# Feed-forward layers of a two-block transformer: the second up projection takes high and low token parts as one 512-column moving side

**Trace summary.** The page is one execution under the profiler, slowest core; times in us unless marked ns, Lnnn a source line. Parts: engine busy times, 40 slices in busy tenths (PEclk is TensorE's granted clock), DMA queues, the critical chain, the costliest instruction groups (busy, mean ns, idle before and its releaser), DMA issues. The chain is left out here.

```text
span 3750.0 us, 57282 instructions
## 1 busy us (share of the span) xinstructions
PE 3580.1 (95%) x21401; PEld 3132.0 (84%) x21401; DVE 2722.3 (73%) x5302; ACT 1700.5 (45%) x2737; POOL 770.7 (21%) x732
## 2 busy tenths in 40 slices
PE   8997999998999989999999999999988999999998
PEld 8875888877888768988899999999975998888887
DVE  5664666665663776888888778888666888888887
ACT  4455445445553465455223233232335654555554
POOL 0001000000010203566344423333110560110010
PEclk9999999999999999999999999999999999999999
DMA  7555656565542113337888878888531457777785
GB/s 268 190 204 226 242 189 221 185 230 198 190 168 108 46 71 124 113 138 287 281 325 299 319 270 296 315 300 323 213 119 36 162 226 269 281 280 267 277 289 187
DMA packets 173198, 818.75 MB, mean 218 GB/s; under 512 B 17824, under 2 KB 57344, under 8 KB 104352
## 3 DMA queue, kind: packets, MB, share of 16 engines
q1 hardware_dynamic: 117712, 595.50, 43.4%
q0 software_dynamic: 54960, 219.92, 16.4%
q10 hardware_dynamic: 288, 0.15, 0.0%
HBM read 767.81 MB, written 45.19 MB: 217 GB/s over the span
## 5 line engine op out<-in xcount | busy, mean ns | idle before, releaser
L256 DVE TENSOR_TENSOR units<-ring,units 128x1024 fp32r<-128x1024 f32 x858 | 1044.9, 1226 | 510.4 <-ACT units L249 509.4
L249 ACT ACTIVATE units<-ring 128x1024 fp32r<-128x1024 f32 x922 | 971.5, 1056 | 917.4 <-PE ps L286 762.9
L285 PE MATMUL ps<-units,weighted 128*128 128x512 f32 (+1 forms) x1280 | 502.4, 392 | 0.0
L286 PE MATMUL ps<-units,weighted 128*128 128x512 f32 (+1 forms) x1280 | 502.3, 392 | 0.0
L284 PE MATMUL ps<-units,weighted 128*128 128x512 f32 (+1 forms) x1280 | 500.6, 391 | 0.0
L284 PE MATMUL ps<-wide_four,units 128*128 128x384 f32 (+2 forms) x1192 | 397.8, 334 | 8.0 <-PEq L4018 4.9
L286 PE MATMUL ps<-wide_four,units 128*128 128x384 f32 (+2 forms) x1192 | 395.9, 332 | 0.0
L285 PE MATMUL ps<-wide_four,units 128*128 128x384 f32 (+2 forms) x1192 | 395.2, 332 | 0.0
L286 PEld LDWEIGHTS ps<-units,weighted 128*128 128x128 f32 (+1 forms) x1280 | 233.5, 182 | 58.8
L285 PEld LDWEIGHTS ps<-units,weighted 128*128 128x128 f32 (+1 forms) x1280 | 233.9, 183 | 52.2
L284 PEld LDWEIGHTS ps<-units,weighted 128*128 128x128 f32 (+1 forms) x1280 | 234.5, 183 | 49.3 <-issue 0.8
(11 more groups left out here) (623 smaller groups left out, 7746.5 us busy)
## 6 DMA issues: line engine op xcount, KB each, us to landing
ring<-in_stream SPq DMA_DIRECT2D x466, 1024.0 KB, 4.9
quad_ring<-in_mod_w POOLq DMA_DIRECT2D x12, 4096.0 KB, 14.4
gates_dram<-gates_place SPq DMA_DIRECT2D x19, 2048.0 KB, 7.5
gates_place<-gates_dram SPq DMA_DIRECT2D x15, 1536.0 KB, 12.3
gates_place<-gates_dram SPq DMA_DIRECT2D x15, 896.0 KB, 6.5
gain_rows<-in_norm_gains SPq DMA_DIRECT2D x6, 512.0 KB, 4.8
gates_place<-gates_place SPq DMA_DIRECT2D x19, 128.0 KB, 2.0
ml_mask<-in_ml_mask SPq DMA_DIRECT2D x1, 2048.0 KB, 7.4
```

The source lines that it names most:

```text
L249: act.activation(K.parts(n)[0], K.raw(n), ACT.Copy).then_inc(K.sig("hi_made").sem, units_to(K, n))
L256: dve.tensor_tensor(lo, K.raw(n), hi.bitcast(FP32), ALU.subtract).then_inc(K.sig("unit_split").sem, units_to(K, n))
L285: pe.matmul(out, w[0], x[1], start=False, stop=False)
L286: return pe.matmul(out, w[1], x[0], start=False, stop=stop)
```

**Timings so far.**

- time, median of 3 runs: 3750.25 us (3746.57 to 3754.26)
- profiled execution: 3751.98 us, span 3750.0 us
- TensorE matmul busy: 3580.1 us, 95%
- TensorE weight load busy: 3132.0 us, 84%
- VectorE busy: 2722.3 us, 73%
- ScalarE busy: 1700.5 us, 45%
- GpSimd busy: 770.7 us, 21%
- mean granted TensorE clock: 0.985 of full speed

**Computes.**

```python
D_FF = 2816
FFN_RES_WEIGHT = 0.5

def swiglu(h, w_gu, w_down):
    g, u = jnp.split(h @ w_gu, 2, axis=-1)
    return (jax.nn.silu(g) * u) @ w_down

def first_block(x, ...):
    for l in range(2):
        x = x + FFN_RES_WEIGHT * rms_norm(swiglu(rms_norm(x, ng[0]), ffn_w_gu[l, 0], ffn_w_down[l, 0]), ng[1])
        ...                                   # a token mixer and memory attention
        x = x + FFN_RES_WEIGHT * rms_norm(swiglu(rms_norm(x, ng[4]), ffn_w_gu[l, 1], ffn_w_down[l, 1]), ng[5])
    return x
```

**Change tried.** The value projection (m = 1) takes the form that the gate projection has: per `k` one matmul of 512 moving columns with the high weights, whose halves are high and low tokens, and one of 256 columns with the low weights. ScalarE copies the second half out of PSUM, VectorE adds the first half, and the hidden product reads that sum from SBUF instead of PSUM. The semaphores of the copies and the adds now count two for a tile.

```diff
@@ feed_forward
         act_out = K.sbuf("silu", [P, 2, SEQ], ctx=local)
         gate = K.sbuf("gate_whole", [P, 2, SEQ], ctx=local)
+        value = K.sbuf("value_whole", [P, 2, SEQ], ctx=local)
@@ up (TensorE)
                 for k in range(KD):
                     if entry is not None and m == 0:
                         entry_column(K, pe, entry, k)
-                    if m == 0:
-                        both = K.ps[:, 4 + 2 * (f % 2), :]
-                        pe.matmul(both, weight[0][:, k, :], columns[:, :, k, :], start=(k == 0), stop=False)
-                        last = pe.matmul(both[:, 0:SEQ], weight[1][:, k, :], columns[:, 0, k, :], start=False, stop=(k == KD - 1))
-                        continue
-                    last = product3(pe, K.ps[:, 4 + 2 * (f % 2) + m, 0:SEQ], [w[:, k, :] for w in weight],
-                                    [columns[:, h, k, :] for h in range(2)], k == 0, k == KD - 1)
+                    both = K.ps[:, 4 + 2 * (f % 2) + m, :]
+                    pe.matmul(both, weight[0][:, k, :], columns[:, :, k, :], start=(k == 0), stop=False)
+                    last = pe.matmul(both[:, 0:SEQ], weight[1][:, k, :], columns[:, 0, k, :], start=False, stop=(k == KD - 1))
                 used(K, last)
@@ step (ScalarE)
-                    act.wait_ge(gated.sem, gated.base + f + 1 + i * TILES_BODY)
+                    act.wait_ge(gated.sem, gated.base + 2 * f + 1 + i * (2 * TILES_BODY))
                     act.activation(act_out[:, f % 2, :], gate[:, f % 2, :], ACT.Silu).then_inc(silued.sem, 1)
+                    act.wait_ge(unit_used, n0 + up_unit(f) + 2 + i * BODY_UNITS)
+                    act.activation(value[:, f % 2, :], K.ps[:, 5 + 2 * (f % 2), SEQ:2 * SEQ], ACT.Copy).then_inc(halved.sem, 1)
                     if ahead is not None and isinstance(i, int):
                         ahead.scalar_step(act, f)
                     if f < FT - 1:
                         split_hi(K, act, n0 + up_unit(f + 1) + 1, i)
                     split_hi(K, act, n0 + down_unit(f), i)
@@ step (VectorE)
-                    dve.wait_ge(halved.sem, halved.base + f + 1 + i * TILES_BODY)
+                    dve.wait_ge(halved.sem, halved.base + 2 * f + 1 + i * (2 * TILES_BODY))
                     dve.tensor_tensor(gate[:, f % 2, :], act_out[:, f % 2, :], K.ps[:, 4 + 2 * (f % 2), 0:SEQ], ALU.add)\
                        .then_inc(gated.sem, 1)
 
-                    dve.wait_ge(unit_used, n0 + up_unit(f) + 2 + i * BODY_UNITS)
+                    dve.wait_ge(halved.sem, halved.base + 2 * f + 2 + i * (2 * TILES_BODY))
+                    dve.tensor_tensor(value[:, f % 2, :], value[:, f % 2, :], K.ps[:, 5 + 2 * (f % 2), 0:SEQ], ALU.add)\
+                       .then_inc(gated.sem, 1)
+                    dve.wait_ge(gated.sem, gated.base + 2 * f + 2 + i * (2 * TILES_BODY))
                     dve.wait_ge(silued.sem, silued.base + f + 1 + i * TILES_BODY)
-                    split_product(dve, whole[:, f % 2, :], hid[:, f % 2, :, :], act_out[:, f % 2, :],
-                                  K.ps[:, 5 + 2 * (f % 2), 0:SEQ], hidden, f, i * TILES_BODY)
+                    split_product(dve, whole[:, f % 2, :], hid[:, f % 2, :, :], act_out[:, f % 2, :], value[:, f % 2, :],
+                                  hidden, f, i * TILES_BODY)
@@ end of feed_forward
-    silued.past(FT), gated.past(FT), halved.past(FT), hidden.past(STEPS * FT), K.sig("pair_scored").past(1)
+    silued.past(FT), gated.past(2 * FT), halved.past(2 * FT), hidden.past(STEPS * FT), K.sig("pair_scored").past(1)
```

**Outcome.** New time over old: 1.0031, so close to no change.

The changed kernel takes 3761.80 us (median of 10 runs, 3758.17 to 3766.72) against 3749.92 us for the kernel before (10 runs): a ratio of 1.0031 with a 95% interval of 1.0023 to 1.0039, slower by about 12 us. The time lies above the stated range. The profiled execution took 3766.16 us, its span is 3764.2 us. The mean granted clock is 0.984 in its ten runs, and 0.984 in 33 timed runs of the kernel before.

A forecast was written before the change was run, and what follows sets the result against it. The prediction took TensorE to bound the kernel where the change acts. From 3750.25 us, a 4.4 us gain and 5.4 us of waits at the layers' ends gave 3751.3 us, predicted as 3751 us, range 3744 to 3759 us.

The forecast's parts named there:

- TensorE bounds the layers, and the later splits are hidden in the steady tile: Steady tile: TensorE never idles; ScalarE's copy and VectorE's add delay splits by 0.85 us, hidden as the unit has 2.68 us.
- strongest slower rival: Steady tiles: later splits also stall TensorE, 0.1 us in each of 88, 3760 us; slower by over 0.2% had chance 0.13.
- About 1.35 us of waits at the two ends of each layer: First tile: TensorE waits about 0.5 us; last down projection: nearly all of 0.85 us more; 5.4 us over four layers.
- The same 1.35 us for the fourth layer: Fourth layer's first and last tile: the same end waits as in every layer, about 1.35 us, counted within 5.4 us.
- A gain of 0.05 us in each of 88 tiles, 4.4 us: Value projection on TensorE: 2.80 instead of 2.85 us, as one weight load in three goes; over 4 layers of 22 tiles.
- The sum, no change that can be told: Whole kernel: 3750.25 - 4.4 + 5.4 = 3751.3 us; within 0.2% had chance 0.80.

**Why the prediction was wrong.**

The main cause of the slowdown is the place of ScalarE's copy and VectorE's add: they stand ahead of the splits of the next units, and where TensorE has no slack it waits for those units. With the copy and add alone, and TensorE's matmuls as before, the kernel took 7.9 us more than before (4.5 to 11.3). With the change in only 12 of the 88 tiles, those at the layers' ends, it took 9.4 us more (6.0 to 12.8). The whole change costs 11.6 us by its ratio (8.6 to 14.6). TensorE's form of the change alone moved the time by 1.9 us (-1.5 to 5.3): none of the forecast gain can be seen. One run doesn't fit: with the old form kept in those 12 tiles, the four layers of its trace lost nearly all of the cost (0.5 us left of 9.7), but the timed kernel still took 7.1 us more than before.

The costs by layer below are differences in one trace each. They are read between the VectorE operations that start when a layer's matmuls have ended. A gain or cost of a whole kernel is always a timed one.

Point by point:

- **TensorE bounds the layers, and the later splits are hidden in the steady tile.** Right. The split begins 0.80 us later (forecast 0.85), and with the copy and add alone the steady tile kept its 8.43 us in the first layer and 8.42 us in the later ones. The forecast's strongest slower rival, 3760 us by a stall of 0.1 us in each of the 88 tiles, came near the time, but its mechanism didn't occur.
- **About 1.35 us of waits at the two ends of each layer.** Right in mechanism and nearly in size for the first three layers: 1.47 to 1.6 us each with the copy and add alone. In the first layer of the changed kernel TensorE waits 0.50 us at the first tile (forecast about 0.5; the unit was wanted at 22.64 us in the trace of before, and not at 22.8), and its wait ahead of the last down projection went from 0.45 to 1.16 us.
- **The same 1.35 us for the fourth layer.** Wrong: with the copy and add alone it cost 4.7 us. This layer mixes other work into its first two and last four tiles, and the prediction counted four equal layers. ScalarE takes its instructions in order. Its copy waits for the end of the value projection, and two squares (2.1 us) and the splits stand behind the copy. The squares used to start 0.61 us ahead of that end and now start 0.47 us behind it, and TensorE's wait for the unit of the second tile's value projection grew from 0.85 to 1.93 us. In three of four traces with that wait, the changed kernel's own among them, the granted clock then fell to half for 3.4 us; in the fourth it stayed, which prices the fall at 1.6 us. The last tiles' periods grew by 0.35 us each, three times (8.84 to 9.18, 8.87 to 9.23, 7.01 to 7.34 us); TensorE waits there for a VectorE operation of that other work, which is queued behind the hidden product. The Trainium skill, page "PSUM — Partial Sum Buffer", section "Engine vs sequencer instructions", states that the queues of ScalarE and VectorE are strictly first in, first out. The trace agrees: ScalarE stands idle for 0.70 us ahead of the copy at 928.66 us, and the squares follow it at 928.94 us, while before they ran without a wait behind the Silu.
- **A gain of 0.05 us in each of 88 tiles, 4.4 us.** This step failed too. It was read from one tile of the first layer, where it nearly held: gate and value projection take 2.80 and 2.81 us there, instead of 2.80 and 2.85. In the other three layers the value projection already took 2.83 us, and with the new form both take 2.82 us, the gate projection included, which took 2.79 us before with the same instructions. The period of a tile went from 8.42 to 8.45 us. Over the four layers the form alone gave 1.2 us back in the first and cost 0.35 to 0.53 us in each of the others: +0.2 us instead of -4.4. The pace of the new form hangs in part on where the tensors lie: with TensorE's moving operand (`h_pair`) and all behind it moved on by 2336 bytes the tile takes 8.41 us, while reserving the 2 KB of the new tensor in the kernel before did nothing. Why an address should do this isn't shown by any run. The Trainium skill, page "TensorE: Matmul & The Clock Gate", section "Back-to-back issue gap", gives N/2.4 + 2.5 ns from start to start for isolated matmuls at full clock, which makes an estimate of 325 ns for a 512- and a 256-column matmul together. Here the pair takes 349 to 353 ns (2.79 and 2.82 us for eight), and the measurement decides.
- **The sum, no change that can be told.** Wrong by 10.5 us. 4.6 us of it are the gain that didn't come and 3.3 us the fourth layer; the copy and add at the ends of the first three layers add 0.5 us. The remaining 2 us lie within the noise of the timed runs.
- **What stays open.** In the changed kernel's trace another 4.5 us lie behind the fourth layer, in instructions that the change doesn't touch. The granted clock goes with them: behind that layer, stretches at half clock cover 102.3 us against 92.1 us before, and at the price above (1.6 us for 3.4 us) the 10.2 us more make about 4.8 us, an estimate. This execution is also one of the slowest of the ten. Their time follows the mean clock: 3766.2 and 3766.7 us at 0.983, 3758.2 us at 0.986. In the other traces the part behind the fourth layer differs from before by -4.6 us (TensorE's form alone, 78.4 us at half clock) to +6.0 us (old form kept at the ends, 102.2 us). Two timed results are not explained by this, as their mean clocks are within 0.0002 of those of the kernel before. The kernel with the old form kept at the ends has 0.5 us more in its four layers and yet took 7.1 us more (3.8 to 10.5). The change with its moving operand moved has 5.6 us in the layers, in a trace without the fall of the clock, and took 10.5 us more (6.4 to 14.2). Whether later code gets systematically slower behind the changed tiles wasn't settled.

**What to carry to other kernels.**

When work is added to a helper engine, look beside the steady tile at the first and the last one, and at every tile in which that engine also carries other work: an instruction that waits for TensorE holds back all that is queued behind it. In the traced layers twelve tiles of 88 made nearly the whole cost here, 9.1 of 9.7 us. And a gain of 0.6% of a tile, read off one layer, has to be read in each layer in which it is to be multiplied.

**What the runs showed of the hardware that was not expected.**

The same stream of matmuls with the same operand shapes ran at two paces, 2.79 and 2.82 us for eight pairs of a 512- and a 256-column matmul, with a granted clock of 1.00 in both stretches. With the new form the pace was 2.79 to 2.81 us in the first layer and 2.82 us in the others, and moving the moving operand and the tensors behind it brought the others to 2.80 and 2.81 us. The place isn't all: in the third layer, with TensorE's form alone changed and all tensors where they were, the gate projection went from 2.79 to 2.82 us when only the value projection beside it took the new form. And the first layer was the slower one in the old form (8.43 us for a tile, against 8.42), while it is the faster one in the new form (8.39 against 8.45).
